# Exps over two key tiles at once in the attention of blocks 3 to 7, from two pairs of PSUM banks

## The chip, the cores and the metric

The kernel runs on the 8 cores of one Trainium2 chip, as one program per core, with no exchange between cores. Each core owns 8 query blocks of 128 positions of one of the two prompts, and one of the eight sample rows. The metric is the device time of the slowest core, in microseconds (us).

## The reference, cut to what matters

One trunk layer of a decoder. Its sparse attention scores all keys with an indexer, keeps the best 256 per query and attends over those with 8 query heads that share 2 key/value heads:

```python
score = einsum('bths,bth->bts', relu(q_idx . k_idx), w_idx)     # indexer
_, idx = lax.top_k(score, top_k)                                # top_k = 256
s = einsum('btkgd,btskd->btkgs', q, k_sel) * HEAD_DIM ** -0.5   # 2 groups x 4 heads
p = softmax(where(valid, s, -inf))
o = einsum('btkgs,btskd->btkgd', p, v_sel)
```

Around it stand the input projection, a gated mixer over chunks of 128 positions, two output projections with gates, the last projection and an RMSNorm. The prompt has 4096 positions, D_MODEL is 2048.

## The kernel before, in words

The kernel doesn't gather the selected keys: it computes all scores up to the block's last key and adds a mask. Stages, in order: keys, values and indexer keys of all 32 blocks; the queries (`units2`); then, for each of the core's 8 blocks i, an index stage and an attention stage, with work of other parts put between; then the gated mixer, the gates and projections (L843 and L1146), and the end.

On PE the main loop runs `idx_block(i + 1)`, waits for DVE's mask of block i (`mask_dve`, L1757), and then computes the attention of block i. Before block 7 the place of the index stage is taken by 8 projection units (`fill_step`, L843). `idx_block` issues index scores (L883) two pairs of tiles ahead, sums them (L899), and fills gaps with steps of the projection units (L925, L926). ACT mirrors it: relu of the index scores (L1264, 1024 columns over two banks), copies of the sums (L1312), the units' outputs (L1289), then `exps(i)`. As Exp and the functions of the units lie in different tables, `exps` begins with a tiny activation (L1268) before which the table is loaded, and the next `idx_block` with another (L1317). DVE bisects the threshold of the next block's selection (L1742, L1745, L1747, 16 rounds), writes the mask (L1757), and normalises the block's output (L1764, L1769, then the copy L1775).

Attention of block i: 2 groups of heads times 4(i+1) key tiles of 128 keys, so 8(i+1) tiles, 32 in block 3 up to 64 in block 7. For one tile

- `att_scores` (PE): the score matmul (L999: 128 keys by 4 heads x 128 queries, 512 columns, one PSUM bank) and the mask matmul (L1000) into the same bank; it signals `("s", n)`. It waits for the exp of tile n-3, which frees the bank; the three banks are `SB = (1, 3, 2)`;
- `exps` (ACT): one exp of 512 columns (L1281) from the bank into one of three 1 KB buffers `PT`; it waits for the scores of the tile and for the PVs of tile n-3, which free the buffer (waits at L1278 and L1280);
- `att_pv` (PE): four matmuls of 129 columns (L1016), one per head, which add weighted values and the row sum into the banks `obank[g]`; they wait for the exp of the tile (L1007), and at the first tile of a group for the output banks as well (L1009, L1012).

Order on PE: scores of tiles 0 and 1, then for each tile k the scores of tile k+2 and the PVs of tile k. After the last but one tile's PVs come the transposes of the first group's output (`att_out`, L1024). Semaphores count events; `Signal.at(event)` is the value to wait for. Each engine's queue is in order, so what stands behind a waiting instruction waits too.

Of the kernel before, what the change touches and what calls it, by code (L numbers as in the profile page):

```python
# [10 lines left out]
AF = mybir.ActivationFunctionType  # L11
# [15 lines left out]
SCALE = float(128 ** -0.5)  # L27
KB = 1024
# [33 lines left out]
def emit(nc, table):  # L62
# [49 lines left out]
    psall = st.enter_context(nc.psum_tensor("psall", [128, 4096], F32))  # L112
    ps = [psall[:, i * 512:(i + 1) * 512] for i in range(8)]
# [10 lines left out]
    def buf(off_kb, nbytes, dtype=BF16, parts=128):  # L124

        return small(BASE + int(off_kb * 1024), nbytes, dtype, parts)
# [7 lines left out]
    identB4 = small(o, 1024); o += 1024  # L134
# [139 lines left out]
    osb_p = [buf(170.5 + g, KB) for g in range(2)]  # L274
    negm = buf(172.5, 8 * KB)
    PT = [buf(180.5 + i, KB) for i in range(3)]
    HK = bs[:, 0:NIT + 1]
    TC = bs[:, 32:32 + NIT + 2]
    cnt = bs[:, 64:65]
# [85 lines left out]
    att_pe = sig("att_pe")  # L365
    att_act = sig("att_act")
# [52 lines left out]
    SB = (1, 3, 2)  # L419
    obank = ((5, 6), (7, 4))  # L420
    atiles = [t for i in range(OWN) for t in attn_tiles(i)]
    anum = {t: n for n, t in enumerate(atiles)}

    last_pair = {i: 8 * gnum[(min(i + 1, OWN - 1), min(i + 1, OWN - 1))] + 7 for i in range(OWN)}
    first_group_after = {i: gnum[(i + 2, 0)] for i in range(OWN - 2)}
# [252 lines left out]
    def pe_program(pe):  # L678
# [47 lines left out]
        for j in range(4):  # L726
            ins = pe.matmul(ps[4 + j][:, 0:512], lhsT=ones_row, rhs=g_row[:, j * 512:(j + 1) * 512], start=True, stop=True)
# [15 lines left out]
        for c in range(16):  # L743
            ins = pe.transpose(out=ps[0][:, c:c + 1], in_=hs_f[0:1, c * 128:(c + 1) * 128], identity=identf[0:1, 0:1])
# [3 lines left out]
        for c in range(16):  # L748
            for g in range(4):
                ins = pe.matmul(ps[2][32 * g:32 * g + 32, 0:160], lhsT=hsP[:, c:c + 32], rhs=Wk3[:, c, 160 * g:160 * g + 160],  # L750
                                start=(c == 0), stop=(c == 15))
# [234 lines left out]
        def att_scores(i, g, kb):  # L986
            n = anum[(i, g, kb)]
            t = n - anum[(i, 0, 0)]
            bk = SB[t % 3]
            tok = slice(i * 128, (i + 1) * 128)  # L990
            if t >= 3:
                pe.wait_ge(att_act.sem, att_act.at(n - 3))
            if t == 0 and i == 0:

                pe.wait_ge(fill_act.sem, fill_act.at((early_unit + EARLY - 1, 1)))
            if t == 0 and i == OWN - 1:

                pe.wait_ge(fill_act.sem, fill_act.at((23, 1)))
            pe.matmul(ps[bk][:, 0:512], lhsT=kT3[:, g, kb * 128:(kb + 1) * 128], rhs=qT3[:, 4 * g:4 * g + 4, tok], start=True, stop=False)  # L999
            pe.matmul(ps[bk][:, 0:512], lhsT=negm[:, kb * 128:(kb + 1) * 128], rhs=identB4, start=False,  # L1000
                      stop=True).then_inc(att_pe.sem, att_pe.up(("s", n)))

        def att_pv(i, g, kb):
            n = anum[(i, g, kb)]
            nkb = 4 * (i + 1)
            pt = PT[n % 3]
            pe.wait_ge(att_act.sem, att_act.at(n))  # L1007
            if kb == 0 and i >= 1:
                pe.wait_ge(att_dve.sem, att_dve.at((i - 1, g, "c")))  # L1009
            if kb == 0 and g == 0:  # L1010
                f = EARLY + sum(units[:i + 2]) if i + 1 < OWN else 24
                pe.wait_ge(fill_act.sem, fill_act.at((f - 1, 1)))  # L1012
            for u in range(4):

                acc = ps[obank[g][u // 2]][:, (u % 2) * 130:(u % 2) * 130 + 129]
                ins = pe.matmul(acc, lhsT=pt[:, u * 128:(u + 1) * 128], rhs=v4[:, kb, g, 0:129], start=(kb == 0 and u % 2 == 0),  # L1016
                                stop=(kb == nkb - 1), skip_group_check=True)
            ins.then_inc(att_pe.sem, att_pe.up(("pv", n)))
# [11 lines left out]
        for i in range(OWN):  # L1030
            if i + 1 < OWN:
                if i >= 1:

                    pe.wait_ge(att_act.sem, att_act.at(anum[(i - 1, 1, 4 * i - 1)]))
                if i == 1:
                    pe.wait_ge(smp_act.sem, smp_act.at("KT"))
                if i == 2:
                    pe.wait_ge(smp_act.sem, smp_act.at("P"))
                if i == 3:
                    pe.wait_ge(smp_dve.sem, smp_dve.at("oaTs"))  # L1040
                idx_block(i + 1)
                pe.wait_ge(idx_act.sem, idx_act.at(last_pair[i]))
                if i == 0:
                    for s in range(16 * early_unit, 16 * (early_unit + EARLY)):
                        fill_step(s)
            else:
                for s in range(16 * tail_unit, 16 * 24):
                    if s == 16 * (tail_unit + 1):
                        pe.wait_ge(gm_act.sem, gm_act.at("z7"))
                        att_out(i - 1, 1)  # L1050
                    fill_step(s)
            pe.wait_ge(mask_dve.sem, mask_dve.at(i))
            if i == 1:
                sample_scores()
            if i == 2:
                sample_pv()
            tiles = attn_tiles(i)
            for t in tiles[:2]:
                att_scores(*t)
            for k, t in enumerate(tiles):  # L1060
                if k + 2 < len(tiles):
                    att_scores(*tiles[k + 2])
                att_pv(*t)
                if i == 0 and k == 3:
                    sample_kT()
                if k == len(tiles) - 2:
                    att_out(i, 0)
# [25 lines left out]
        for c in range(16):  # L1093
            for g in range(4):
                ins = pe.matmul(ps[2][32 * g:32 * g + 32, 0:256], lhsT=hsP[:, c:c + 32], rhs=wv3[:, c, g * 256:(g + 1) * 256],
                                start=(c == 0), stop=(c == 15))
# [3 lines left out]
        for i in range(OWN):  # L1100
            if i == 1:
                pe.wait_ge(gm_dve.sem, gm_dve.at(("s", "row")))
            if i == 2:
# [3 lines left out]
                for g in range(8):  # L1107
                    ins = pe.transpose(out=ps[6][:, g:g + 1], in_=ws0[:, g * 128:(g + 1) * 128], identity=identf[0:1, 0:1])
# [8 lines left out]
        for m in range(32):  # L1117
            n, cb, br = NG + m, m // 2, m % 2
# [14 lines left out]
            for c in range(8):  # L1133
                ins = thirds((3, 4, 5), w3[:, c, :], src3[:, c, :], c == 0, c == 7)
# [17 lines left out]
        for i in range(OWN):  # L1152
# [6 lines left out]
            if i == OWN - 2:  # L1159

                pe.wait_ge(fin_dve.sem, fin_dve.at((OWN - 3, "x", 1)))
                for c in range(16):
                    for gi in range(4):
                        ins = pe.matmul(ps[5][32 * gi:32 * gi + 32, 0:512], lhsT=smb[:, 32 + c:64 + c], rhs=v3(wo[gi][c // 4], 4)[:, c % 4, :],
                                        start=(c == 0), stop=(c == 15))
# [3 lines left out]
    def act_program(act):  # L1169
# [33 lines left out]
        for j in (2, 3):  # L1203
            ins = act.copy(out=gbc[:, j * 512:(j + 1) * 512], in_=ps[4 + j][:, 0:512])
# [32 lines left out]
        for n, (kind, j) in enumerate(units2):  # L1237
# [11 lines left out]
            for t in range(2):  # L1249
                src = ps[banks2(n)[t]][:, 0:352]  # L1250
                if kind == "q":
                    ins = act.copy(out=qT3[:, j, SPL[t]:SPL[t + 1]], in_=src)
                else:
                    ins = act.copy(out=qiT4[:, 44 * t:44 * t + 44, j, :], in_=v3(src, 44))
# [11 lines left out]
        def exps(i):  # L1266

            act.activation(out=tbl[:, i:i + 1], in_=epsc[:, 0:1], func=AF.Exp)  # L1268
            for t in attn_tiles(i):
                n = anum[t]  # L1270
                if t[1:] == (1, 0) and i == 0:
                    act.wait_ge(smp_pe.sem, smp_pe.at("KT"))
                    act.copy(out=KTs, in_=psb[0][:, 0:512]).then_inc(smp_act.sem, smp_act.up("KT"))
                if t[1:] == (1, 0) and i == 1:
                    act.wait_ge(smp_pe.sem, smp_pe.at("S"))
                    act.activation(out=Psf[:, 0:16], in_=ps[0][:, 0:16], func=AF.Exp, scale=SCALE)
                    act.activation(out=Psf[0:1, 16:24], in_=ps[0][0:1, 16:24], func=AF.Exp, scale=SCALE).then_inc(smp_act.sem, smp_act.up("P"))
                act.wait_ge(att_pe.sem, att_pe.at(("s", n)))  # L1278
                if n >= 3:
                    act.wait_ge(att_pe.sem, att_pe.at(("pv", n - 3)))  # L1280
                act.activation(out=PT[n % 3], in_=ps[SB[(n - anum[(i, 0, 0)]) % 3]][:, 0:512], func=AF.Exp, scale=SCALE).then_inc(att_act.sem, att_act.up(n))  # L1281

        def unit_out(f, hf):

# [93 lines left out]
        for m in range(32):  # L1378
            n, cb, br = NG + m, m // 2, m % 2
# [4 lines left out]
            for t in range(3):  # L1384
                ins = act.activation(out=gt[:, SPL[t]:SPL[t + 1]], in_=ps[t][:, 0:SPL[t + 1] - SPL[t]], func=AF.Sigmoid)  # L1385
# [33 lines left out]
    def dve_program(dve):  # L1419
# [280 lines left out]
        def bracket():  # L1700
# [8 lines left out]
            dve.wait_ge(self_dve.sem, v)  # L1709
            v = done(dve.tensor_scalar(out=HK, in0=pow2[:, 0:NIT + 1], scalar1=w0, scalar2=None, op0=ALU.mult))  # L1710
            dve.wait_ge(self_dve.sem, v)
            v = done(dve.tensor_tensor(out=TC[:, 0:1], in0=lo0, in1=HK[:, 0:1], op=ALU.add))
            dve.wait_ge(self_dve.sem, v)
# [37 lines left out]
        def mask(i):  # L1751
            span = 512 * (i + 1)
            v = done(dve.tensor_tensor(out=thr[:, i:i + 1], in0=TC[:, NIT:NIT + 1], in1=HK[:, NIT:NIT + 1], op=ALU.subtract))
            dve.wait_ge(self_dve.sem, v)
# [340 lines left out]
```

## Time and profile before

| | |
|---|---|
| time of the runs (3) | median 1628.53 us, 1626.4 to 1629.82 |
| the profiled execution's own time | 1630.89 us |
| span of its slowest core (core 6) | 1629.8 us |
| spans of all cores | 1620.3 to 1629.8 us |
| busy on core 6: PE, DVE, ACT, POOL | 92%, 53%, 47%, 10% |
| exps of the attention (L1281), all blocks | 288 of 512 columns, 169.4 us busy |
| score, mask and PV matmuls (L999, L1000, L1016) | 113.3, 99.5 and 113.4 us busy |
| index relus (L1264) | 288 of 1024 columns, 281.8 us busy |

All rows are of core 6, and times of the trace count from the start of its span. PE is TensorE's matmuls, PEld its weight loads, DVE VectorE, ACT ScalarE. A matmul's row lasts until its result is out, while the next one begins before that; the distance of two starts is the engine's pace. Some matmul rows are missing from a trace, so the counts of L1000 are below 288.

### The profile page before, as it was taken

The page shows a single profiled execution, that of the slowest core. Times are in us where ns is not written, and L with a number is a line of the kernel's source. Part 1 is how long each engine was busy: PE and PEld are TensorE (multiplying, and loading weights), DVE is VectorE, ACT ScalarE, POOL GpSimd, SP SyncE. Part 2 cuts the span into 40 slices and gives each one's busy share as a digit, 9 for nine tenths or more (in the row PEclk, how much of TensorE's full clock was granted, in tenths as well). Part 3 has the DMA queues.
Part 4 walks back from the last instruction along what each step waited for, and adds up shares of the span by engine and source line. Part 5 has one row for each costly group of instructions (what it writes and reads, how often), then busy time and mean ns, then how long its engine had stood idle before and what let it go on. Part 6 is the DMA issues. An engine that isn't in the chain of part 4 may idle for free.

```text
span 1629.8 us, 29883 instructions; the slowest of 8 cores (1620.3 to 1629.8 us)
## 1 busy us (share of the span) xinstructions
PE 1496.6 (92%) x10743; PEld 849.4 (52%) x10866; DVE 868.4 (53%) x1542; ACT 771.2 (47%) x1230; POOL 157.8 (10%) x315
## 2 busy tenths in 40 slices
PE   4999988999988788898989889999899999999997
PEld 2566656666633343434344346664466666666443
DVE  2877720015777888787877869707621122121334
ACT  3766622200258798998889885284211110111112
POOL 1232221000010000000000000101011111110000
PEclk9999999999999899999999999999999999999999
DMA  8988636543241111111120222863178885443542
GB/s 188 276 255 249 204 72 104 93 73 56 41 67 32 21 21 20 21 20 21 21 40 2 40 40 40 150 175 91 21 111 129 126 124 86 73 72 54 173 151 115
DMA packets 41535, 149.30 MB, mean 92 GB/s; under 512 B 5657, under 2 KB 6188, under 8 KB 35119
## 3 DMA queue, kind: packets, MB, share of 16 engines
q0 software_dynamic: 28032, 89.68, 31.7%
q1 hardware_dynamic: 13362, 57.72, 11.5%
q8 instruction: 92, 1.51, 0.4%
q14 instruction: 49, 0.40, 0.1%
HBM read 192.97 MB, written 25.18 MB: 134 GB/s over the span
## 4 chain that ended last, share of the span: by engine, by line
PE 77%; DVE 7%; ACT 6%; issue 5%; DMA 4%; POOL 1%; DVEq 0%; ACTq 0%; POOLq 0%
PE psall L843 34%; PE psall L883 6%; PE psall L711 6%; PE psall L925 6%; PE psall L1146 6%; DVE arena L1742 4%; PE psall L1076 3%; PE psall L1016 3%; PE psall L999 3%; ACT arena L1281 2%; PE psall L899 2%; PE psall L1000 2%; PE psall L712 2%; ACT arena L1264 2%; PE psall L683 2%
## 5 line engine op out<-in xcount | busy, mean ns | idle before, releaser
L843 PE MATMUL psall<-arena 128*128 128x352 bf16 (+1 forms) x3888 | 596.8, 310 | 1.7 <-DVE arena L1515 1.7
L843 PEld LDWEIGHTS psall<-arena 128*128 128x128 bf16 x3888 | 372.8, 98 | 181.8 <-issue 1.9
L1742 DVE TENSOR_SCALAR_CACHE_REDUCE arena<-arena 128x512 uint8<-128x512 f32 (+7 forms) x128 | 334.3, 2612 | 15.0 <-DVE arena L1747 1.0
L1264 ACT ACTIVATE arena<-psall 128x1024 bf16<-128x1024 f32 x288 | 281.8, 1027 | 38.5 <-PE psall L883 38.1
L883 PE MATMUL psall<-arena 128*128 128x512 bf16 x552 | 171.3, 392 | 29.1 <-ACT arena L1264 24.6
L1894 DVE TENSOR_TENSOR arena<-psall,arena 128x352 f32<-128x352 f32 (+1 forms) x96 | 43.4, 508 | 265.2 <-PE psall L843 265.2
L1281 ACT ACTIVATE arena<-psall 128x512 bf16<-128x512 f32 x288 | 169.4, 596 | 24.6 <-PE psall L1000 5.4
L1385 ACT ACTIVATE arena<-psall 128x352 f32<-128x352 f32 (+1 forms) x96 | 36.8, 456 | 291.0 <-PE psall L843 291.0
L711 PE MATMUL psall<-arena 128*128 128x512 bf16 x480 | 140.9, 386 | 10.2 <-ACT arena L1200 7.2
L925 PE MATMUL psall<-arena 128*128 128x512 bf16 x495 | 145.6, 384 | 3.0 <-DMA arena<-wfm 1.4
L1016 PEld LDWEIGHTS psall<-arena 128*128 128x128 bf16 x1152 | 87.3, 98 | 80.3 <-issue 18.4
L1016 PE MATMUL psall<-arena 128*128 128x129 bf16 x1152 | 113.4, 221 | 9.1 <-ACT arena L1281 6.9
L999 PE MATMUL psall<-arena 128*128 128x512 bf16 x288 | 113.3, 394 | 3.2 <-ACT arena L1300 1.5
L712 PE MATMUL psall<-arena 128*128 128x128 bf16 x512 | 113.4, 222 | 1.9 <-issue 0.2
L1146 PE MATMUL psall<-arena 128*128 128x512 bf16 x501 | 110.0, 379 | 0.7 <-issue 0.2
L1000 PE MATMUL psall<-arena 128*128 128x512 bf16 x256 | 99.5, 389 | 0.0
L711 PEld LDWEIGHTS psall<-arena 128*128 128x128 bf16 x512 | 50.8, 99 | 74.1 <-issue 19.4
L1146 PEld LDWEIGHTS psall<-arena 128*128 128x128 bf16 x512 | 50.0, 98 | 60.5 <-issue 0.8
L899 PE MATMUL psall<-arena 128*32 128x512 bf16 x576 | 59.3, 401 | 24.2 <-ACT arena L1264 13.9
L1428 DVE SCALAR_TENSOR_TENSOR arena<-arena 128x2048 bf16<-128x2048 f32 (+1 forms) x33 | 77.6, 2351 | 5.5 <-DVE arena L1424 5.2
L883 PEld LDWEIGHTS psall<-arena 128*128 128x128 bf16 x576 | 37.4, 98 | 80.2 <-issue 55.1
L608 POOL DMA_DIRECT2D arena<-wfm x24 | 13.0, 544 | 584.9 <-PE psall L926 468.2
(292 smaller groups left out, 1448.0 us busy)
## 6 DMA issues: line engine op xcount, KB each, us to landing
arena<-x_all SPq DMA_DIRECT2D x40, 1024.0 KB, 8.5
arena<-wfm POOLq DMA_DIRECT2D x80, 512.0 KB, 7.1
arena<-wout POOLq DMA_DIRECT2D x16, 512.0 KB, 8.4
y_own<-arena POOLq DMA_DIRECT2D x8, 1024.0 KB, 4.2
spill<-arena SPq DMA_DIRECT2D x24, 256.0 KB, 6.3
arena<-spill SPq DMA_DIRECT2D x3, 2048.0 KB, 17.5
knew<-arena POOLq DMA_DIRECT2D x32, 128.0 KB, 6.2
vnew<-arena POOLq DMA_DIRECT2D x32, 128.0 KB, 6.9
```

The lines of the kernel that those rows point to most:

```text
L711: pe.matmul(ps[bKV][:, 0:512], lhsT=htb3[:, c, :], rhs=Wk3[:, c, 0:512], start=(c == 0), stop=(c == 15))
L712: ins = pe.matmul(ps[bKI][:, 0:128], lhsT=htb3[:, c, :], rhs=Wk3[:, c, 512:640], start=(c == 0), stop=(c == 15))
L843: ins = pe.matmul(ps[banks[t]][:, 0:SPL[t + 1] - SPL[t]], lhsT=w_c, rhs=src_c[:, SPL[t]:SPL[t + 1]], start=first, stop=last)
L883: ins = pe.matmul(ps[pa + u][:, 0:512], lhsT=qiT[:, t8 * 128:(t8 + 1) * 128], rhs=kiT_all[:, cols], start=True, stop=True)
L925: pe.matmul(ps[banks[hf]][:, 0:512], lhsT=w3[:, c, :], rhs=hT3[:, c, hf * 512:(hf + 1) * 512], start=(c == 0), stop=(c == 15))
L999: pe.matmul(ps[bk][:, 0:512], lhsT=kT3[:, g, kb * 128:(kb + 1) * 128], rhs=qT3[:, 4 * g:4 * g + 4, tok], start=True, stop=False)
L1000: pe.matmul(ps[bk][:, 0:512], lhsT=negm[:, kb * 128:(kb + 1) * 128], rhs=identB4, start=False, stop=True).then_inc(att_pe.sem, att_pe.up(( ...
L1016: ins = pe.matmul(acc, lhsT=pt[:, u * 128:(u + 1) * 128], rhs=v4[:, kb, g, 0:129], start=(kb == 0 and u % 2 == 0), stop=(kb == nkb - 1), s ...
L1146: ins = pe.matmul(ps[banks[gi]][0:nparts, 0:512], lhsT=lhs_fn(c), rhs=v3(wo[gi][c // 4], 4)[:, c % 4, :], start=(c == 0), stop=(c == 15))
L1264: act.activation(out=Rb[n % 4], in_=psall[:, pa * 512:(pa + 2) * 512], func=AF.Relu).then_inc(idx_act.sem, idx_act.up(n))
L1281: act.activation(out=PT[n % 3], in_=ps[SB[(n - anum[(i, 0, 0)]) % 3]][:, 0:512], func=AF.Exp, scale=SCALE).then_inc(att_act.sem, att_act.u ...
L1742: v = done(dve.tensor_scalar(out=jnk3[:, 0:span], in0=accs[i % 2][:, 0:span], scalar1=TC[:, k:k + 1], scalar2=None, op0=ALU.is_ge, op1=ALU ...
```

## The change

For blocks 3 to 7 (`wide(i)`) two tiles that follow one another, an even and an odd key tile, make a pair. Scores of pair p go to banks 0 and 1 if p is even, 2 and 3 if odd, with one signal per pair. One exp of 1024 columns reads both banks and writes one of two 2 KB buffers `PW`, which lie where `PT` lies (and 1 KB beyond it). The bank pair is freed by the exp of pair p-2, the buffer by the PVs of pair p-2. PE's order becomes: scores of four tiles, then after the PVs of each pair p the scores of pair p+2. Blocks 0 to 2 stay as they are.

```diff
+    PW = [buf(180.5 + 2 * i, 2 * KB) for i in range(2)]
...
+    def wide(i):
+        return i >= 3
+
+    def pair_of(i, g, kb):
+
+        n1 = anum[(i, g, kb | 1)]
+        return n1, (n1 - anum[(i, 0, 0)]) // 2
...
         def att_scores(i, g, kb):
             n = anum[(i, g, kb)]
             t = n - anum[(i, 0, 0)]
-            bk = SB[t % 3]
+            n1, p = pair_of(i, g, kb)
+            bk = 2 * (p % 2) + kb % 2 if wide(i) else SB[t % 3]
             tok = slice(i * 128, (i + 1) * 128)
-            if t >= 3:
+            if wide(i):
+                if p >= 2 and kb % 2 == 0:
+                    pe.wait_ge(att_act.sem, att_act.at(n1 - 4))
+            elif t >= 3:
                 pe.wait_ge(att_act.sem, att_act.at(n - 3))
...
-            pe.matmul(ps[bk][:, 0:512], lhsT=negm[:, kb * 128:(kb + 1) * 128], rhs=identB4, start=False,
-                      stop=True).then_inc(att_pe.sem, att_pe.up(("s", n)))
+            ins = pe.matmul(ps[bk][:, 0:512], lhsT=negm[:, kb * 128:(kb + 1) * 128], rhs=identB4, start=False, stop=True)
+            if not wide(i) or kb % 2 == 1:
+                ins.then_inc(att_pe.sem, att_pe.up(("s", n)))
...
-            pt = PT[n % 3]
-            pe.wait_ge(att_act.sem, att_act.at(n))
+            n1, p = pair_of(i, g, kb)
+            pt = PW[p % 2][:, kb % 2 * 512:(kb % 2 + 1) * 512] if wide(i) else PT[n % 3]
+            pe.wait_ge(att_act.sem, att_act.at(n1 if wide(i) else n))
...
-            for t in tiles[:2]:
+            for t in tiles[:4 if wide(i) else 2]:
                 att_scores(*t)
             for k, t in enumerate(tiles):
-                if k + 2 < len(tiles):
-                    att_scores(*tiles[k + 2])
-                att_pv(*t)
+                if wide(i):
+                    att_pv(*t)
+                    if k % 2 == 1 and k + 3 < len(tiles):
+                        att_scores(*tiles[k + 3])
+                        att_scores(*tiles[k + 4])
+                else:
+                    if k + 2 < len(tiles):
+                        att_scores(*tiles[k + 2])
+                    att_pv(*t)
...
+                n1, p = pair_of(*t)
+                if wide(i):
+                    if t[2] % 2 == 1:
+                        continue
+                    act.wait_ge(att_pe.sem, att_pe.at(("s", n1)))
+                    act.wait_ge(att_pe.sem, att_pe.at(("pv", n1 - 4 if p >= 2 else anum[(i, 0, 0)] - 1)))
+                    act.activation(out=PW[p % 2], in_=psall[:, (p % 2) * 1024:(p % 2) * 1024 + 1024], func=AF.Exp, scale=SCALE).then_inc(
+                        att_act.sem, att_act.up(n1))
```

In the diff, `k + 3` and `k + 4` after the odd tile k = 2p + 1 are the two tiles of pair p + 2.

## Rows read from the trace of the kernel before

**Rows 1.** The page's busy line: us (share of the span) xinstructions.

```profile
PE 1496.6 (92%) x10743; PEld 849.4 (52%) x10866; DVE 868.4 (53%) x1542; ACT 771.2 (47%) x1230; POOL 157.8 (10%) x315
```

**Rows 2.** The chain of work that ended last, shares of the span by engine.

```profile
PE 77%; DVE 7%; ACT 6%; issue 5%; DMA 4%; POOL 1%; DVEq 0%; ACTq 0%; POOLq 0%
```

**Rows 3.** Windows in blocks 3, 5, 7: us, busy by engine, clock, DMA share, GB/s.

```profile
663.00:682.00 19.00, 18.84 (x171) 11.97 (x172) 16.14 (x30) 16.72 (x29) 0.00 (x0) 1.00 0.09 24
...
844.00:874.00 30.00, 29.73 (x270) 18.89 (x273) 23.88 (x32) 26.47 (x46) 0.00 (x0) 1.00 0.07 19
...
1056.00:1097.00 41.00, 40.67 (x370) 25.92 (x375) 0.99 (x4) 36.37 (x62) 0.00 (x0) 1.00 0.77 188
```

**Rows 4.** Timeline of PE, block 7: start, us, engine, line, op, tiles, count.

```profile
1057.71 0.38 PE L999 MATMUL psall<-arena 128*128 128x512 bf16 x1
1057.93 0.38 PE L1000 MATMUL psall<-arena 128*128 128x512 bf16 x1
1058.15 0.39 PE L1016 MATMUL psall<-arena 128*128 128x129 bf16 x4
1058.37 0.38 PE L999 MATMUL psall<-arena 128*128 128x512 bf16 x1
...
1059.25 0.38 PE L1000 MATMUL psall<-arena 128*128 128x512 bf16 x1
1059.47 0.39 PE L1016 MATMUL psall<-arena 128*128 128x129 bf16 x4
...
1063.66 0.38 PE L999 MATMUL psall<-arena 128*128 128x512 bf16 x1
```

**Rows 5.** Timeline of ACT in the same stretch.

```profile
1058.46 0.60 ACT L1281 ACTIVATE arena<-psall 128x512 bf16<-128x512 f32 x1
```

**Rows 6.** Timeline, start of block 6's attention; in brackets idle time and releaser.

```profile
955.49 0.83 PE L999 MATMUL psall<-arena 128*128 128x512 bf16 x2
...
956.59 0.38 PE L1000 MATMUL psall<-arena 128*128 128x512 bf16 x1
...
957.66 1.55 ACT L1281 ACTIVATE arena<-psall 128x512 bf16<-128x512 f32 x3
...
958.69 0.39 PE L1016 MATMUL psall<-arena 128*128 128x129 bf16 x4 [1.72 <-ACT arena L1281]
```

**Rows 7.** Timeline, end of block 3's attention and the index stage behind it.

```profile
682.03 0.67 PE L1016 MATMUL psall<-arena 128*128 128x129 bf16 x6
682.23 0.60 ACT L1281 ACTIVATE arena<-psall 128x512 bf16<-128x512 f32 x1
...
682.53 0.39 PE L1024 MATMUL psall<-arena 128*128 128x128 bf16 x4
682.85 1.28 ACT L1317 ACT_TABLE_LOAD   x1
...
682.97 0.39 PE L1016 MATMUL psall<-arena 128*128 128x129 bf16 x4
...
683.42 0.81 PE L883 MATMUL psall<-arena 128*128 128x512 bf16 x3
...
684.25 2.92 ACT L1264 ACTIVATE arena<-psall 128x1024 bf16<-128x1024 f32 x3
```

**Rows 8.** The line of the index relus: ns min/median/max, first and last start.

```profile
L1264 ACT ACTIVATE arena<-psall x288: 1005/1023/1072, 442.7 to 954.0; 128x1024 bf16<-128x1024 f32 x144
```

**Rows 9.** Dies' span and clock; windows of block 4's attention and block 6's index stage.

```profile
die 0 (median of its cores): 1622.8 us, clock 0.981
die 1 (median of its cores): 1629.3 us, clock 0.977
...
740.00:772.00 32.00, 29.94 (x245) 18.34 (x251) 23.57 (x35) 26.70 (x46) 0.00 (x0) 0.89 0.14 25
...
875.00:955.00 80.00, 71.28 (x439) 27.19 (x446) 59.20 (x54) 69.52 (x81) 2.15 (x4) 1.00 0.17 31
```

**Rows 10.** Timeline: mask of block 7 on DVE, first scores of block 7 on PE.

```profile
1049.09 2.35 DVE L1757 TENSOR_SCALAR arena<-arena 128x4096 bf16<-128x4096 f32 x1 [0.18 <-DVE arena L1753]
...
1053.29 0.38 PE L999 MATMUL psall<-arena 128*128 128x512 bf16 x1 [1.51 <-ACT arena L1300]
```

More of the change, by code:

```diff
@@ L1277, in exps @@
                     act.activation(out=Psf[0:1, 16:24], in_=ps[0][0:1, 16:24], func=AF.Exp, scale=SCALE).then_inc(smp_act.sem, smp_act.up("P"))
[L1278 to L1281, printed above, removed]
+                n1, p = pair_of(*t)
[6 more added lines that the diff above has]
+                        att_act.sem, att_act.up(n1))
+                else:
+                    act.wait_ge(att_pe.sem, att_pe.at(("s", n)))
+                    if n >= 3:
+                        act.wait_ge(att_pe.sem, att_pe.at(("pv", n - 3)))
+                    act.activation(out=PT[n % 3], in_=ps[SB[(n - anum[(i, 0, 0)]) % 3]][:, 0:512], func=AF.Exp, scale=SCALE).then_inc(
+                        att_act.sem, att_act.up(n))
         def unit_out(f, hf):
```

## The prediction

> **What bounds the kernel now.** The busy line of the page comes first [rows 1]: PE is busy for 92% of the span, DVE for 53%, ACT for 47%. The chain of waits agrees, with 77% of its length on PE [rows 2]. These are averages over stages, so the stages of the change are read next, in the windows of three of the five attention blocks [rows 3]: in 19 to 41 us each, PE is busy for 99% and the granted clock is 1.00. ACT is busy for 88 to 89%. So in the attention itself PE is the bound, and the exps, though nearly always running, follow it.
>
> The timeline shows how closely [rows 4]. One tile is a score matmul (L999), a mask matmul (L1000) and four PV matmuls (L1016). From 1057.71 to 1063.66 are nine tiles, 0.661 us each, and each start follows the one before by 0.22 us (the four PVs by 0.22 us together), with no hole. A tile's mask matmul starts at 1057.93, its exp at 1058.46 [rows 5]: 0.53 us later, which holds the rest of the matmul, the signal and ACT's two waits. The exp lasts 0.60 us and ends at 1059.06; that tile's PVs start only at 1059.47, 0.41 us after. Where PE really waits for an exp, PVs start 0.14 us after its end (exp 682.23 + 0.60 = 682.83, PVs 682.97) [rows 7]. So each exp has 0.41 - 0.14 = 0.27 us in hand. What decides is this latency, not ACT's throughput.
>
> **The change, part by part.** Blocks 3 to 7 have 32, 40, 48, 56 and 64 tiles: 16, 20, 24, 28 and 32 pairs, 120 in all. *ACT* loses 120 of its 240 exps there, and each left is twice as wide. The trace has no exp of 1024 columns. The nearest row is relu, also ACTIVATE from PSUM to bf16 at 128x1024: 1.005 to 1.072 us, median 1.023 [rows 8]. Far bounds are 1.20 above (two exps of 0.60) and 0.95 below (three queued exps take 1.55 us, so a start each 0.48) [rows 6]. I take 1.02, the relu of the same shape and engine. ACT's work falls by 120 x (1.20 - 1.02) = 22 us, worth nothing by itself, as PE's work hides it. Dropping every other signal and wait is put at nothing too: it leaves PE's matmuls the same, and [rows 4] have no hole that it could close. Their starts are told to 0.01 us; two such steps a pair as a bound, in a loop that holds a pair's PE work once for two pairs, would be 1 us in all.
>
> *PE's steady order* becomes: eight PVs of pair p, then four matmuls of scores of pair p+2. The work of a pair stays 2 x 0.661 = 1.32 us. Follow one pair. Its last mask matmul starts at 0 and is issued by 0.22. Its exp starts at 0.53, ends at 1.55, and its PVs may start at 1.69. In between PE has the PVs of the pair before (0.44) and the scores of the pair after (0.88), so it is free at 0.22 + 1.32 = 1.54, rounding to 0.01. The wait is 1.69 - 1.54 = **0.16 us** (0.155 before rounding). It doesn't come at each pair: a wait of one pair delays the scores behind it in PE's queue, and with those the need for the next exp, which is then ready in time. So 0.16 us for each two pairs. This is the loop that two bank pairs force: the scores of pair p+2 need the exp of pair p out of the banks. In a block of P pairs there are (P - 2)/2 such waits: 7, 9, 11, 13 and 15, together 55. **55 x 0.16 = 8.8 us.**
>
> *The start of a block.* For block 6 scores begin at 955.49, but the first exp starts at 957.66, behind ACT's table load; the first PVs at 958.69 [rows 6]. The load stays, and hides the fourth score tile now issued ahead (ready at about 957.3). The first exp lasts 1.02 in place of 0.59, so first PVs come 0.43 us later. One tile less then stands between them and the last scores: -0.66.
>
> *The end of a block.* Before, two exps are late by little: last scores issued, PVs (0.22), a wait of 0.17, PVs, transposes (L1024), a wait of 0.20, PVs: 1.28 us in all [rows 7]. After, the last pair's exp is alone on the path: 1.69 - 0.22 = 1.47 us from the last issue, then 0.22 for PVs, 0.22 for transposes and 0.22 for PVs: 2.15. That is +0.88, and one of the 55 waits lies within it: -0.16. Edges together: 0.43 - 0.66 + 0.88 - 0.16 = **0.49 us a block**, which counts in blocks 6 and 7, after which PE goes straight on with its own work. After blocks 3 to 5 it is ACT that holds the next stage: table load from 682.85, first relu at 684.25, 1.42 us after the last exp's end [rows 7]. There the end of the last exp counts, so the tail is +0.42 rather than +0.88, and the edges give 0.43 - 0.66 + 0.42 - 0.16 = 0.03. But PE now has 0.14 + 3 x 0.22 = 0.81 us after that exp (0.37 before), so the first index scores come 0.45 later, and their relu at about 1.57 instead of 1.42: +0.15. **0.18 x 3 = 0.5 us, 0.49 x 2 = 1.0 us.**
>
> *DVE* searches the selection of the next block beside this. The mask of block 7 is done at 1051.44, its scores start at 1053.29 [rows 10]. Both move with the end of block 6, as DVE waits for its last PVs too, so these 1.8 us stay. No DMA and no step of SP's or POOL's queue is moved.
>
> Sum: 8.8 + 0.5 + 1.0 = 10.3 us on the profiled execution's 1630.9 (span 1629.8), or 1641.2. That execution lies 2.4 us above the median of the runs, 1628.5, so I forecast **1638.8**.
>
> In the trace a stream of weight loads and matmuls goes at 0.22 us for 512 columns and 0.055 for 129 [rows 4]. The Trainium skill (TensorE: Matmul & The Clock Gate, section Back-to-back issue gap) gives a sustained 131 ns at 512 columns and 81 ns at 128 for such streams; a pair would then be some 1.17 us of PE work, the chain would stick out by 0.39 us instead of 0.16, and the estimate from that page would be 1651 us. The trace disagrees, with 0.661 us a tile against 0.586.
>
> **Rivals.** *B, the cover holds (not slower).* It has one mechanism: the wide exp is handed over within PE's 1.54 us, so PE never waits in the steady part. Its point of decision is an exp of 1.02 - 0.16 = 0.86 us or less. Only the edges are left, 0.27 - 0.66 + 0.72 = 0.33 in blocks 6 and 7 and about nothing in the others: +0.7 us, 1629.2. For it speaks that queued ACTIVATEs start 0.48 apart though each lasts 0.60 [rows 6], so part of the length is latency; against it, that PVs here start 0.14 us after an exp's end, not before [rows 7], and that all relus of this width took over 1.005 [rows 8]. 0.12.
>
> *C, faster.* PE's clock fell to its 1.2 GHz level in the window of block 4 (0.89 over 32 us), and this core's die shows 0.977 against 0.981 and 6.5 us more [rows 9]. PE stands idle for 1.7 us at a block's start [rows 6], which may bring such a fall. If the new order spares it, at most 0.11 x 32 = 3.5 us come back. Only together with B does that pass the bound: 1626. 0.05.
>
> *D, dearer.* The exp out of two banks lasts as long as two, 1.20: the chain sticks out by 0.18 more, 55 + 5 times: +10.8, 1649.6. Or the new waits bring falls of the clock, 3.5 us each. Against: the index stage of block 6, in which PE is idle for 11%, held 1.00 over 80 us [rows 9], and the new steady part is idle for 6%. 0.08.
>
> *E, the loop is there but smaller.* An exp of 0.95 us leaves 0.07 less at 60 places: -4.2, 1634.6; this is within my own case.
>
> **How the numbers follow.** My case (with E) has 0.75, B 0.12, C 0.05, D 0.08. What the measurement can tell from no change is about 0.2%, or 3.3 us. My case is slower nearly throughout; of B nearly all is within 0.2%. That gives faster 0.06, same 0.13, slower 0.81. Range: down from 1638.8 to 1632 for a shorter exp and one fall of the clock less, up to 1647 for an exp of 1.10 (+4.8) and one fall more (+3.5).
>
> **What would show it.** Right: exps of about 1.02 us; in the steady part pairs of starts of about 1.32 and 1.48 us by turns, mean 1.40 against 1.32; PE waiting for the exp line by some 9 us more; ACT's busy time down by about 22 us; block 7 from first score to last PV about 2.9 us longer than now, block 3 about 1.6. Wrong: an even 1.32 us per pair (B), a wait of 0.16 at every pair, a block that is shorter than now, or growth of the span outside these five blocks.

## The result and the profile after

The changed kernel took 1639.68 us (median of 5 runs, from 1639.19) against 1628.53 us (5 runs, from 1625.93) for the kernel before. The ratio is 1.0073, 95% interval 1.0056 to 1.0091: slower by about 12 us. One run of each kernel was slow (1731.52 and 1737.14 us); medians, here and below, are over all runs, while ratios and intervals are over the fast runs alone, whose medians lie 12.1 us apart here (1639.56 against 1627.47). The profiled execution took 1639.44 us, its slowest core is core 0. The rows of after are of that core; L1012 is now the score matmul, L1013 the mask matmul, L1031 the PVs, L1305 the wide exp, L1285 the index relu, L1039 the transposes, L892 the index scores, L908 their sums.

The page's first lines:

```profile
span 1638.4 us, 29531 instructions; the slowest of 8 cores (1633.3 to 1638.4 us)
...
PE 1509.7 (92%) x10866; PEld 842.6 (51%) x10866; DVE 868.0 (53%) x1542; ACT 752.3 (46%) x1110; POOL 157.8 (10%) x315
```

ACT has 120 instructions fewer and is busy for 19 us less [rows 1], DVE as before. A reader of this line alone would look for a gain. The windows in blocks 3, 5 and 7 (columns as in [rows 3]) already tell more: ACT fell from 88% to 71 to 73% of a window, and PE fell too, from 99% to 98 or 99%, at the same clock.

```profile
665.00:683.00 18.00, 17.90 (x154) 9.84 (x153) 15.49 (x23) 13.01 (x14) 0.00 (x0) 1.00 0.02 6
846.00:876.00 30.00, 29.27 (x251) 16.07 (x249) 22.72 (x25) 22.01 (x23) 0.00 (x0) 1.00 0.02 6
1061.00:1104.00 43.00, 42.24 (x364) 23.39 (x361) 0.99 (x4) 30.65 (x31) 0.00 (x0) 1.00 0.75 178
```

The timeline of PE and ACT in block 7 answers to [rows 4, 5]:

```profile
1066.18 0.61 PE L1031 MATMUL psall<-arena 128*128 128x129 bf16 x8
...
1067.29 0.38 PE L1013 MATMUL psall<-arena 128*128 128x512 bf16 x1
1067.50 0.61 PE L1031 MATMUL psall<-arena 128*128 128x129 bf16 x8
1067.82 1.02 ACT L1305 ACTIVATE arena<-psall 128x1024 bf16<-128x1024 f32 x1 [0.46 <-PE psall L1013]
...
1068.61 0.38 PE L1013 MATMUL psall<-arena 128*128 128x512 bf16 x1
1068.98 0.62 PE L1031 MATMUL psall<-arena 128*128 128x129 bf16 x8
...
1070.31 0.61 PE L1031 MATMUL psall<-arena 128*128 128x129 bf16 x8
...
1071.79 0.61 PE L1031 MATMUL psall<-arena 128*128 128x129 bf16 x8
```

PVs begin 1.32, 1.48, 1.33 and 1.48 us after each other. Where it is 1.32, PVs follow the mask matmul by 0.21 us (1067.29 to 1067.50), as in a full queue. Where it is 1.48, they follow by 0.37 (1068.61 to 1068.98), so PE stood for 0.16 us. That pair's mask matmul began at 1067.29, its exp at 1067.82 (+0.53) and ended at 1068.84 (+1.02), PVs at 1068.98 (+0.14). All three terms are the forecast's.

The hole can't be seen as idle time: the row of a 512-column matmul lasts 0.38 us while the next may start after 0.22, so its record covers a hole of up to 0.16. The waits of PE on all five blocks (columns: us in total, times, longest) show less than half of the loss:

```profile
PE psall L892 <- ACT arena L1285: 15.1, 20, 1.4
PE psall L1031 <- ACT arena L1305: 11.4, 12, 1.6
PE psall L908 <- ACT arena L1285: 8.5, 4, 3.1
```

The same line of before, over its five blocks, is

```profile
PE psall L1016 <- ACT arena L1281: 4.7, 5, 1.7
```

The 12 waits after are five at the blocks' starts (1.63, 1.63, 1.63, 1.57 and 0.74, in all 7.2), five at their ends (0.76 and four of 0.71, in all 3.6) and two of 0.33 and 0.28 us behind a late exp (last section); the five before are all at the starts. So the 6.7 us more are 2.5 at the starts, 3.6 at the ends and 0.6 behind late exps; the 55 waits of 0.16 us are not among them.

The line of the wide exp (ns min/median/max), and the end of block 3, which answers to [rows 7]:

```profile
L1305 ACT ACTIVATE arena<-psall x120: 1004/1023/1024, 661.6 to 1103.2; 128x1024 bf16<-128x1024 f32 x120
```

```profile
682.34 0.38 PE L1013 MATMUL psall<-arena 128*128 128x512 bf16 x1
682.66 0.61 PE L1031 MATMUL psall<-arena 128*128 128x129 bf16 x8
682.87 1.02 ACT L1305 ACTIVATE arena<-psall 128x1024 bf16<-128x1024 f32 x1 [0.35 <-PE psall L1013]
683.91 1.28 ACT L1348 ACT_TABLE_LOAD   x1
684.04 0.39 PE L1031 MATMUL psall<-arena 128*128 128x129 bf16 x4 [0.76 <-ACT arena L1305]
684.26 0.39 PE L1039 MATMUL psall<-arena 128*128 128x128 bf16 x4
684.48 0.39 PE L1031 MATMUL psall<-arena 128*128 128x129 bf16 x4
684.71 1.03 PE L892 MATMUL psall<-arena 128*128 128x512 bf16 x4
...
685.46 2.94 ACT L1285 ACTIVATE arena<-psall 128x1024 bf16<-128x1024 f32 x3
```

From the last scores' issue (682.34 + 0.22) to the end of the last PVs (684.48 + 0.22) are 2.14 us. The first relu starts 1.57 us after the last exp's end (683.89 to 685.46), 1.42 before.

The lengths of the five blocks, from the first score matmul to the end of the last PVs, stand in a table for all kernels. Each is the least of the eight cores, since a fall of the clock at some cores' block starts lengthens a few by up to 2.4 us.

| kernel | block 3 | 4 | 5 | 6 | 7 | sum |
|---|---|---|---|---|---|---|
| before | 23.55 | 28.86 | 34.13 | 39.41 | 43.85 | 169.8 |
| changed | 25.30 | 30.86 | 36.46 | 42.29 | 47.07 | 182.0 |
| two narrow exps a pair | 23.00 | 28.55 | 33.58 | 38.82 | 43.28 | 167.2 |
| third buffer | 23.53 | 28.82 | 34.11 | 39.36 | 43.82 | 169.6 |
| exp of 928 columns | 24.66 | 30.12 | 35.51 | 41.19 | 45.81 | 177.3 |
| exp of 832 columns | 24.02 | 29.27 | 34.56 | 40.13 | 44.54 | 172.5 |
| scores three ahead, narrow | 22.89 | 28.18 | 33.46 | 38.75 | 43.17 | 166.5 |
| mask matmul twice | 27.27 | 33.42 | 39.58 | 46.05 | 51.37 | 197.7 |
| narrow tail | 24.47 | 30.15 | 35.67 | 41.43 | 46.33 | 178.1 |

The whole loss is in these blocks: +12.2 us in their sum (+11.4 in the mean of the eight cores, 170.9 to 182.3, as three cores of before lost time to the clock in block 4). Behind blocks 3, 4 and 5 about 0.3 us each are given back, as the next stage is timed from the last exp: the least times to the next block's first score went from 56.54, 68.57 and 80.81 us to 56.26, 68.30 and 80.52. Behind block 7 the cores took 533.1 to 533.6 us against 532.5 to 532.8; the kernel with narrow exps and scores three ahead shows 532.4 to 533.9 there, so these 0.7 us come without wide exps as well. The mean span of the cores went from 1625.7 to 1636.6 us.

### The profile page after: what moved, and what is told of

Its sections match the earlier page's. It is cut to its first block, busy times and chain, and to the rows that moved or that the text cites. A ratio compares the mean times of both kernels' runs of the same rounds, so it can differ in the third digit from the quotient of the medians.

```text
span 1638.4 us, 29531 instructions; the slowest of 8 cores (1633.3 to 1638.4 us)
## 1 busy us (share of the span) xinstructions
PE 1509.7 (92%) x10866; PEld 842.6 (51%) x10866; DVE 868.0 (53%) x1542; ACT 752.3 (46%) x1110; POOL 157.8 (10%) x315
## 4 chain that ended last, share of the span: by engine, by line
PE 80%; DVE 7%; ACT 5%; issue 4%; DMA 3%; POOL 1%; DVEq 0%; ACTq 0%; POOLq 0%
PE psall L852 33%; PE psall L720 7%; PE psall L892 6%; PE psall L934 6%; PE psall L1167 6%; PE psall L1031 4%; PE psall L1012 3%; PE psall L1013 3%; PE psall L1097 3%; DVE arena L1773 3%; PE psall L908 2%; ACT arena L1285 2%; PE psall L721 2%; PE psall L692 2%; DMA arena<-wkvki 1%
## 5 line engine op out<-in xcount | busy, mean ns | idle before, releaser
L852 PEld LDWEIGHTS psall<-arena 128*128 128x128 bf16 x3888 | 373.0, 98 | 181.5 <-issue 2.0
L1285 ACT ACTIVATE arena<-psall 128x1024 bf16<-128x1024 f32 x288 | 282.1, 1028 | 38.4 <-PE psall L892 37.6
L892 PE MATMUL psall<-arena 128*128 128x512 bf16 x576 | 174.9, 388 | 28.1 <-ACT arena L1285 25.5
L720 PE MATMUL psall<-arena 128*128 128x512 bf16 x512 | 145.0, 384 | 9.3 <-ACT arena L1221 7.3
L934 PE MATMUL psall<-arena 128*128 128x512 bf16 x512 | 150.0, 387 | 1.6 <-DMA arena<-wfm 1.6
L1305 ACT ACTIVATE arena<-psall 128x1024 bf16<-128x1024 f32 x120 | 122.1, 1022 | 46.0 <-PE psall L1013 44.5
L1012 PE MATMUL psall<-arena 128*128 128x512 bf16 x288 | 111.9, 388 | 2.9 <-ACT arena L1331 1.5
L1167 PE MATMUL psall<-arena 128*128 128x512 bf16 x512 | 110.9, 379 | 0.0
L1013 PE MATMUL psall<-arena 128*128 128x512 bf16 x288 | 110.8, 385 | 0.0
L1031 PEld LDWEIGHTS psall<-arena 128*128 128x128 bf16 x1152 | 72.1, 97 | 71.8 <-issue 61.5
L1031 PE MATMUL psall<-arena 128*128 128x129 bf16 x1152 | 94.3, 220 | 13.7 <-ACT arena L1305 11.4
L720 PEld LDWEIGHTS psall<-arena 128*128 128x128 bf16 x512 | 50.4, 99 | 72.2 <-issue 16.8
L1167 PEld LDWEIGHTS psall<-arena 128*128 128x128 bf16 x512 | 50.0, 98 | 60.6 <-issue 0.8
L908 PE MATMUL psall<-arena 128*32 128x512 bf16 x576 | 59.3, 402 | 23.1 <-ACT arena L1285 13.9
L892 PEld LDWEIGHTS psall<-arena 128*128 128x128 bf16 x576 | 37.4, 98 | 80.3 <-issue 54.8
```

What stands on the lines that cost most here:

```text
L720: pe.matmul(ps[bKV][:, 0:512], lhsT=htb3[:, c, :], rhs=Wk3[:, c, 0:512], start=(c == 0), stop=(c == 15))
L852: ins = pe.matmul(ps[banks[t]][:, 0:SPL[t + 1] - SPL[t]], lhsT=w_c, rhs=src_c[:, SPL[t]:SPL[t + 1]], start=first, stop=last)
L892: ins = pe.matmul(ps[pa + u][:, 0:512], lhsT=qiT[:, t8 * 128:(t8 + 1) * 128], rhs=kiT_all[:, cols], start=True, stop=True)
L934: pe.matmul(ps[banks[hf]][:, 0:512], lhsT=w3[:, c, :], rhs=hT3[:, c, hf * 512:(hf + 1) * 512], start=(c == 0), stop=(c == 15))
L1013: ins = pe.matmul(ps[bk][:, 0:512], lhsT=negm[:, kb * 128:(kb + 1) * 128], rhs=identB4, start=False, stop=True)
L1167: ins = pe.matmul(ps[banks[gi]][0:nparts, 0:512], lhsT=lhs_fn(c), rhs=v3(wo[gi][c // 4], 4)[:, c % 4, :], start=(c == 0), stop=(c == 15))
```

## The experiments

Two narrow exps, the third buffer, 832 columns and scores three ahead ran beside one another (kernel before there: median 1629.64 us), 928 columns, the double mask, the narrow tail and the changed kernel again on another occasion and chip (1631.28 us). The ratios are to the kernel before of the same occasion.

### Two narrow exps in the new order

```diff
-            if not wide(i) or kb % 2 == 1:
-                ins.then_inc(att_pe.sem, att_pe.up(("s", n)))
+            ins.then_inc(att_pe.sem, att_pe.up(("s", n)))
...
-            pe.wait_ge(att_act.sem, att_act.at(n1 if wide(i) else n))
+            pe.wait_ge(att_act.sem, att_act.at(n))
...
-                    act.activation(out=PW[p % 2], in_=psall[:, (p % 2) * 1024:(p % 2) * 1024 + 1024], ...
+                    act.activation(out=PW[p % 2][:, h * 512:(h + 1) * 512], in_=ps[2 * (p % 2) + h][:, 0:512], ...
```

> Theory L (the wide exp's latency: 1.02 us from signal to hand-over against 1.32 us of PE work): two exps of 512 columns hand the first tile over earlier and the second 0.95 us after the last scores are issued, inside the 1.32 us, so every pair takes 1.32 us and the blocks get back the 8.8 us of the steady part and most of the edges: about 1625 to 1627 us, ratio to before 0.998 to 1.000. Rival O (the order costs, eight PVs and then four score matmuls, whatever the exps are): pairs stay at 1.40 us on average, ratio 1.005 to 1.007.

Measured: 1625.59 us, ratio 0.9968 (0.9942 to 0.9994), a little below the 0.998 expected. The timeline of PE in block 7 shows PVs of one pair after the other:

```profile
1064.63 0.61 PE L1030 MATMUL psall<-arena 128*128 128x129 bf16 x8
1065.95 0.61 PE L1030 MATMUL psall<-arena 128*128 128x129 bf16 x8
1067.28 0.61 PE L1030 MATMUL psall<-arena 128*128 128x129 bf16 x8
```

An even 1.32 us. So the order of the matmuls, the four banks and the scores two pairs ahead cost nothing; rival O falls. The new order alone is a gain: it beats the kernel before by 2.6 us in the five blocks and the changed kernel by 14.8.

### A third buffer for the wide exp

```diff
-    PW = [buf(180.5 + 2 * i, 2 * KB) for i in range(2)]
+    PW = [buf(180.5 + 2 * i, 2 * KB) for i in range(2)] + [Rb[3]]
...
-            pt = PW[p % 2][:, kb % 2 * 512:(kb % 2 + 1) * 512] if wide(i) else PT[n % 3]
+            pt = PW[p % 3][:, kb % 2 * 512:(kb % 2 + 1) * 512] if wide(i) else PT[n % 3]
...
-                    act.wait_ge(att_pe.sem, att_pe.at(("pv", n1 - 4 if p >= 2 else anum[(i, 0, 0)] - 1)))
+                    act.wait_ge(att_pe.sem, att_pe.at(("pv", n1 - 6 if p >= 3 else anum[(i, 0, 0)] - 1)))
...
-                    att_pv(*t)
-                    if k % 2 == 1 and k + 3 < len(tiles):
-                        att_scores(*tiles[k + 3])
-                        att_scores(*tiles[k + 4])
+                    if k % 2 == 0 and k + 4 < len(tiles):
+                        att_scores(*tiles[k + 4])
+                        att_scores(*tiles[k + 5])
+                    att_pv(*t)
```

> Exps stay wide and bank pairs stay two, but a third 2 KB buffer lets the scores of pair p+2 go ahead of the PVs of pair p. Theory L: the loop from one exp of a bank pair to the next is then hand-over 0.14 + scores 0.88 + signal 0.31 + exp 1.02 = 2.35 us for two pairs, under PE's 2.64, so pairs take an even 1.32 us; with the edges about 1627 us, ratio to before 0.999 (0.998 to 1.001). Rival W (a wide exp over two banks is itself harmful to PE, or late starts of ACT are the cost): pairs stay above 1.36 us on average, ratio above 1.003.

The edit does two things: it adds the buffer, and with it PE issues the scores of pair p+2 before the PVs of pair p. Measured: 1628.72 us, ratio 0.9982 (0.9949 to 1.0015). Exps last what they did in the changed kernel, and pairs are even:

```profile
L1305 ACT ACTIVATE arena<-psall x120: 1005/1024/1025, 662.6 to 1094.2; 128x1024 bf16<-128x1024 f32 x120
```

```profile
1064.83 0.61 PE L1031 MATMUL psall<-arena 128*128 128x129 bf16 x8
1066.15 0.61 PE L1031 MATMUL psall<-arena 128*128 128x129 bf16 x8
1067.48 0.61 PE L1031 MATMUL psall<-arena 128*128 128x129 bf16 x8
```

So neither the wide exp nor the two bank pairs are harmful in themselves. What costs is that the exp stands in one loop with the pair's PVs and scores. With the PVs out of it, 2.35 us for two pairs fit under PE's 2.64. The gain of ACT's time is still worth nothing: the kernel is level with the one before.

### Shorter exps: 832 and 928 columns

```diff
-                    act.activation(out=PW[p % 2], in_=psall[:, (p % 2) * 1024:(p % 2) * 1024 + 1024], ...
+                    act.activation(out=PW[p % 2][:, 192:1024], in_=psall[:, (p % 2) * 1024 + 192:(p % 2) * 1024 + 1024], ...
```

> The changed kernel with exps of 832 instead of 1024 columns; the exps of the first 192 columns of each pair are left out. Nothing else differs, on PE nothing at all. Theory L: the exp lasts 1.02 - 0.16 = 0.86 us, which is the point of decision, so the wait of 0.16 us at every second pair falls to 0 to 0.01 and the blocks shorten by about 9 us: about 1629 to 1631 us, ratio to before 1.000 to 1.002. Rivals O and W: PE's order and the pairs of banks are as in the changed kernel, so the time stays at 1637 or more, ratio 1.005 to 1.007.

Measured: 1631.99 us, ratio 1.0005 (0.9982 to 1.0029). For 928 columns the 192 is 96:

> The changed kernel with exps of 928 columns; the exps of the first 96 columns of each pair are left out. Theory L: exp 0.94 us, so the wait at every second pair is half, 0.08 us: 4.4 us less in the steady part and 0.4 in the edges, about 1635, block 7 about 45.8 us. Rival T (a threshold elsewhere, as a clock that falls with each wait): no change or all of the gain at once, as in the run with 832 columns, where block 7 took 44.6.

Measured: 1639.20 us, ratio 1.0052 (1.0030 to 1.0075). The 1635 us expected are of the first chip; beside the changed kernel on this one the five blocks are 4.7 us shorter (182.0 to 177.3) where 4.8 were expected. The exps' lines, first 832, then 928 columns:

```profile
L1305 ACT ACTIVATE arena<-psall x120: 845/864/865, 661.7 to 1096.7; 128x832 bf16<-128x832 f32 x120
```

```profile
L1305 ACT ACTIVATE arena<-psall x120: 925/944/946, 662.0 to 1102.0; 128x928 bf16<-128x928 f32 x120
```

and PE's timeline with 928 columns:

```profile
1064.53 0.61 PE L1031 MATMUL psall<-arena 128*128 128x129 bf16 x8
1065.93 0.61 PE L1031 MATMUL psall<-arena 128*128 128x129 bf16 x8
1067.26 0.61 PE L1031 MATMUL psall<-arena 128*128 128x129 bf16 x8
1068.66 0.61 PE L1031 MATMUL psall<-arena 128*128 128x129 bf16 x8
```

Steps of 1.40, 1.33 and 1.40: the wait is 0.08 instead of 0.16. Block 7 takes 47.07, 45.81 and 44.54 us with exps of 1.023, 0.944 and 0.864 us. The exp's length counts at 16 places of block 7: the start, 14 waits before the last scores, and the tail, within which the 15th wait lies. 16 times 0.079 are 1.26, and 1.26 and 1.27 were measured. This is a straight line, with no threshold between 0.86 and 1.02 us. Nothing but the exp's length differed here, so that length is the cause.

### Scores three tiles ahead, narrow exps

```diff
-            for t in tiles[:4 if wide(i) else 2]:
+            for t in tiles[:3 if wide(i) else 2]:
                 att_scores(*t)
             for k, t in enumerate(tiles):
...
+                ahead = 3 if wide(i) else 2
+                if k + ahead < len(tiles):
+                    att_scores(*tiles[k + ahead])
+                att_pv(*t)
```

The two `PW` buffers serve as four of 1 KB here, and each tile has its own signal and bank.

> Order of tiles and exps of 512 columns as before, but in blocks 3 to 7 with the fourth bank and a fourth 1 KB buffer, scores three tiles ahead. Theory L: steady part unchanged at 0.661 us a tile; one more score tile lies in the idle start of each block (-0.44) and one of PV work more covers the last exps (-0.22): -0.66 us in each of five blocks, about 1625 us, ratio 0.998. Rival (the fourth bank or buffer gives nothing, as the start is bound by the table load and the tail by the last exp): ratio 1.000, within 0.001.

Measured: 1627.61 us, ratio 0.9978 (0.9951 to 1.0005). In the blocks it is the shortest of all: 0.66 us less than before in blocks 3, 6 and 7 (23.55 to 22.89, 39.41 to 38.75), 3.3 us in all. The runs together can't tell it from no change at 95%.

### More work for PE in the same loop

```diff
+            if wide(i) and kb % 2 == 1:
+                pe.matmul(ps[bk][:, 0:512], lhsT=negm[:, kb * 128:(kb + 1) * 128], rhs=identB4, start=False, stop=False)
             ins = pe.matmul(ps[bk][:, 0:512], lhsT=negm[:, kb * 128:(kb + 1) * 128], rhs=identB4, start=False, stop=True)
```

> The changed kernel with the mask matmul of each pair's second tile issued twice in blocks 3 to 7 (0.215 us more PE work a pair; the scores that aren't selected are lowered twice). Theory L: PE's pair is then 1.54 us, more than half of the loop (0.14 + 1.54 + 0.31 + 1.02 = 3.01 us for two pairs), so PE never waits and the work hides in what were waits: +23.7 of work, -8 of waits, about +16 us over the changed kernel; block 7 from first score to last PV about 51.3 us. Rival A (the cost of the change is a fixed amount per pair or per exp, no matter what PE does): the extra work adds to it, about +24 us, block 7 about 53.6.

Measured: 1657.79 us, ratio 1.0150 (1.0114 to 1.0186); in the blocks 15.7 us over the changed kernel (197.7 to 182.0), block 7 51.37. So 8 of the 23.7 us of added work (110 of the 120 added matmuls at 0.215 us; the first two of each block lie before its first PVs) vanished in the waits, and rival A falls. PVs of neighbouring pairs are 1.53 us apart:

```profile
1091.92 0.61 PE L1033 MATMUL psall<-arena 128*128 128x129 bf16 x8
...
1093.45 0.62 PE L1033 MATMUL psall<-arena 128*128 128x129 bf16 x8
```

### A narrow tail

```diff
+    def tail(i, g, kb):
+        return wide(i) and g == 1 and kb >= 4 * i + 2
...
+                if tail(*t):
+                    h = t[2] % 2
+                    act.wait_ge(att_pe.sem, att_pe.at(("s", n)))
+                    act.wait_ge(att_pe.sem, att_pe.at(("pv", n1 - 4)))
+                    act.activation(out=PW[p % 2][:, h * 512:(h + 1) * 512], in_=ps[2 * (p % 2) + h][:, 0:512], ...
```

The two tiles of that pair get their own signals and waits as well.

> The changed kernel with the last pair of each block's tiles in two exps of 512 columns, all else wide. Theory L: the last tile's exp then ends about 1.06 us after the last scores are issued instead of 1.33, and the last but one's at about 0.58, so the tail after the last scores is 1.42 us instead of 2.16: block 7 from first score to last PV 0.7 us shorter, about 46.3; in all blocks together 2.7 us less, 1637. Rival (the tail term is not there, all the cost is in the steady part): block 7 stays at 47.1.

Measured: 1638.73 us, ratio 1.0045 (1.0031 to 1.0060); block 7 46.33 us, 3.9 us less in the five blocks (182.0 to 178.1), and the median 3.3 us less than the changed kernel's (1641.98) where 2.7 were expected. The end of block 7 (PVs L1034, transposes L1042):

```profile
1102.56 0.38 PE L1016 MATMUL psall<-arena 128*128 128x512 bf16 x1
1102.65 1.08 ACT L1307 ACTIVATE arena<-psall 128x512 bf16<-128x512 f32 x2
1102.87 0.91 PE L1034 MATMUL psall<-arena 128*128 128x129 bf16 x12
1103.62 0.39 PE L1042 MATMUL psall<-arena 128*128 128x128 bf16 x4
1103.88 0.39 PE L1034 MATMUL psall<-arena 128*128 128x129 bf16 x4
```

From the last issue (1102.56 + 0.22) to the end of the last PVs (1103.88 + 0.22) are 1.32 us, against 2.14 for a wide last exp (1.42 was expected). The tail term is there.

### The changed kernel again

> The changed kernel unaltered, on this chip beside the others, as their yardstick: ratio to before within the interval of its first measurement, 1.006 to 1.009, and block 7 at 47.1 us.

Measured: 1641.98 us, ratio 1.0072 (1.0043 to 1.0100), the same blocks to 0.02 us on the other chip. So the lengths of blocks may be compared over both occasions.

## Why the prediction was right, point by point

- **PE is the bound and ACT's saved time is worth nothing.** Shown: ACT was busy for 19 us less, and the version that keeps this saving without the wait (third buffer) is level with the kernel before.
- **The exp's length.** Taken from the relu row at 1.02; measured 1.023.
- **0.16 us at every second pair, 55 times, 8.8 us.** Shown by the steps of 1.32 and 1.48, and by the straight line through 1024, 928 and 832 columns.
- **The edges.** Tail 2.14 us (forecast 2.15), relu after the last exp at 1.57 (1.57). The start was 1.37 us from first exp to first PVs in block 6 against 1.03 before, as the rows below show; +0.34 where 0.43 was forecast. In blocks 3, 5 and 7 of the kernel before it was 0.93, and there the difference is the 0.43; why it was 0.1 longer in [rows 6] stays open.

```profile
957.36 0.38 PE L1012 MATMUL psall<-arena 128*128 128x512 bf16 x1
...
959.46 1.92 ACT L1305 ACTIVATE arena<-psall 128x1024 bf16<-128x1024 f32 x2
960.83 0.61 PE L1031 MATMUL psall<-arena 128*128 128x129 bf16 x8 [1.57 <-ACT arena L1305]
```

- **The sum.** Forecast for the five blocks, first score to last PV, 8.8 + 5 x 0.49 = 11.3 us; measured 12.2. The sum left out two terms (last section). At the change from the first group of heads to the second, PVs wait 0.11 us more in each block, 0.5 in all; the forecast put the wait for the output banks, which stands there, at nothing without a word. And one exp in each of blocks 6 and 7 starts 0.28 us late, 0.6 in all. Block by block the growth was 1.75, 2.00, 2.33, 2.88 and 3.22 us where 1.61, 1.93, 2.25, 2.57 and 2.89 were forecast. The median moved by 11.2 us (12.1 by the runs that the ratio rests on), where 10.3 were forecast. A term of the size of 1 us is so near the spread of the runs that the blocks show it and the medians don't.
- **A sign that failed.** "PE waiting for the exp line by some 9 us more" was wrong: that view rose by 6.7 us, and by other waits than those meant. A matmul's record hides a hole of 0.16 us. It was the wrong place to look, not the wrong cause.
- **ACT's busy time** fell by 19 us, not 22. About half of the 3 us is rounding (240 exps of 0.597 less 120 of 1.022 are 20.6), the rest is overlap: a view's busy time counts overlapping exps once, and narrow ones in a queue overlap [rows 6].
- **Rivals.** B would need a hand-over within 0.86 us; the run with 832 columns is that case, and gave 1.0005. C didn't come, as the time rose; but the fall of the clock that it builds on did move. In the trace before, block 4 took 31.1 to 31.2 us on cores 5 to 7 (granted clock 0.91 from 738 to 774 us) and 28.9 on the others; in the changed kernel's trace core 5 alone took 31.6 (0.91), the others 30.9 to 31.0. With exps of 928 columns two cores took 32.2 where the rest took 30.1 to 30.4, so the new order doesn't keep the fall away. It came and went from core to core and trace to trace, and its cause wasn't tried. D didn't come: the exp lasted 1.02 us, and the clock was 1.00 in the three windows. In the trace a pair's PE work stayed at 1.32 us, so the 1.17 us and the estimate of 1651 us by the Trainium skill (TensorE: Matmul & The Clock Gate, section Back-to-back issue gap) stay off: 1639.68 was measured.

## What to carry to other kernels

Merging two instructions of a helper engine saved its time and lengthened its latency (0.60 to 1.02 us); as another engine was the bound, only the latency counted. Write down the loop: hand-over, the work that stands between, signal, instruction, per number of buffers, and compare it with the bound engine's work for the same number of tiles. If it is longer, take something out of the loop (a third buffer, or two narrow instructions on the same banks) before widening. Count each wait that stands in front of an instruction of the loop, too: with the slack gone, an idle-looking one showed as 0.11 us (next section).

## What the runs showed that was not expected

Two things made the blocks longer than the loop alone would. The first stands in the middle of each block, where the second group of heads begins. In block 3 of the changed kernel:

```profile
672.45 0.38 PE L1013 MATMUL psall<-arena 128*128 128x512 bf16 x1
...
672.98 1.02 ACT L1305 ACTIVATE arena<-psall 128x1024 bf16<-128x1024 f32 x1 [0.46 <-PE psall L1013]
...
674.25 0.61 PE L1031 MATMUL psall<-arena 128*128 128x129 bf16 x8
```

The exp is on time (0.53 us after the start of the mask matmul), but the PVs follow its end by 0.25 us (674.00 to 674.25) instead of 0.14, and come 1.58 us after those before, where 1.48 was usual. They are the first of their group, and wait not only for the exp but for the output banks too (L1024), which had long been free. All eight cores show this at the change of group in all five blocks. The first PVs of a block have three waits, and follow their exp by 0.36 us. So each wait more in front of the PVs went with about 0.11 us more behind the exp; that the wait itself takes them, and not the change of banks or DVE's work on the first group at that time, wasn't tried. The kernel before has the same waits, but its PVs came 0.41 us after an exp's end anyway, and no step shows them.

The second is an exp that starts late though all it waits for is there. In block 7 of the changed kernel:

```profile
1072.89 0.38 PE L1013 MATMUL psall<-arena 128*128 128x512 bf16 x1
...
1074.87 0.61 PE L1031 MATMUL psall<-arena 128*128 128x129 bf16 x8 [0.28 <-ACT arena L1305]
```

```profile
1071.94 1.02 ACT L1305 ACTIVATE arena<-psall 128x1024 bf16<-128x1024 f32 x1 [0.30 <-PE psall L1013]
1073.70 2.07 ACT L1305 ACTIVATE arena<-psall 128x1024 bf16<-128x1024 f32 x2 [0.73 <-PE psall L1031]
```

The exp starts 0.81 us after the start of its mask matmul (1072.89 to 1073.70) instead of 0.53, and the next PVs are late by as much: 1.76 us from those before. The view names PVs (L1031) as what the exp waited for, but the program has it wait only for the PVs of two pairs back, which began at 1071.79. There is one such exp in block 6 and one in block 7, the same on all eight cores. The kernel before has them too: there

```profile
1087.83 1.09 ACT L1281 ACTIVATE arena<-psall 128x512 bf16<-128x512 f32 x2 [0.36 <-PE psall L1016]
```

is such an exp, and its tile took 0.03 us more, since each exp had 0.27 us in hand. What delays these instructions stays open; it wasn't tried.

So the slack that the change used up had also absorbed these two: 5 x 0.11 and 2 x 0.28 us are 1.1, against the 0.9 us by which the blocks grew beyond the sum. The start of block 6, which grew by 0.09 less than forecast, accounts for part of the rest.
